# Out-of-bound indices for the empty slots of the expert blocks, with a bounds check on the gathers and scatters

**Profiler page.** One profiled execution on the slowest core, in us unless ns is written; L12 is line 12 of the kernel. 1 busy time (PEld: TensorE's weight loads), 2 busy tenths in 40 slices (PEclk: granted clock), 3 DMA queues, 4 the chain that ended last, 5 costly groups with the idle time before them and its releaser, 6 DMA issues.

```text
span 1347.7 us, 13887 instructions
## 1 busy us (share of the span) xinstructions
PE 1112.0 (83%) x5446; PEld 633.5 (47%) x5446; DVE 415.8 (31%) x859; ACT 271.3 (20%) x559; POOL 148.8 (11%) x175
## 2 busy tenths in 40 slices
PE   5999999996888778999799998699938978878440
PEld 3544555543677666666354558344423422222110
DVE  2001232323664756534421013133352111111105
ACT  2000366634332323210200003122100100000001
POOL 1000355501010100100200000000101111100003
PEclk9999999997998989999899998799968988889765
DMA  9211013101113211500644200653695999999346
GB/s 261 63 63 62 1 63 141 63 0 68 63 64 109 73 67 62 157 0 0 217 181 155 100 0 1 249 187 125 251 387 223 427 423 428 424 426 426 157 199 265
DMA packets 76099, 223.54 MB, mean 166 GB/s; under 512 B 18011, under 2 KB 27099, under 8 KB 67214
## 3 DMA queue, kind: packets, MB, share of 16 engines
q1 hardware_dynamic: 70388, 202.19, 39.4%
q0 software_dynamic: 5616, 20.45, 3.8%
q10 hardware_dynamic: 42, 0.17, 0.1%
HBM read 201.39 MB, written 21.40 MB: 165 GB/s over the span
## 4 chain that ended last, share of the span: by engine, by line
PE 58%; issue 17%; DMA 14%; DVE 7%; ACT 2%; POOL 1%; SPq 1%; POOLq 0%; DVEq 0%; ACTq 0%
PE bank L427 18%; PE bank L423 15%; DMA sb_ew2b<-w_expert 10%; PE bank L2149 5%; PE bank L1086 3%; PE bank L2173 2%; DMA sb_xg<-h_rows,sb_small 1%; PE bank L1626 1%; PE bank L1696 1%; DMA pair_rows<-sb_yb,sb_small 1%; PE bank L2136 1%; DMA sb_W<-cache_mem_v 1%; PE bank L733 1%; PE bank L1091 1%; PE bank L753 1%
## 5 line engine op out<-in xcount | busy, mean ns | idle before, releaser
L427 PE MATMUL bank<-sb_W,sb_act_a 128*128 128x512 f32 x480 | 218.5, 602 | 1.7 <-issue 1.0
L423 PE MATMUL bank<-sb_act_a,sb_W 128*128 128x512 f32 (+1 forms) x768 | 214.7, 438 | 1.3 <-DVE sb_act_a L355 1.3
L423 PEld LDWEIGHTS bank<-sb_act_a,sb_W 128*128 128x128 f32 x768 | 116.6, 192 | 93.8 <-issue 92.0
L427 PEld LDWEIGHTS bank<-sb_W,sb_act_a 128*128 128x128 f32 x480 | 88.5, 193 | 101.0 <-issue 99.4
L1086 PE MATMUL bank<-sb_x 128*128 128x128 f32 x512 | 69.5, 287 | 9.7 <-DVE sb_x L1475 6.2
L1086 PEld LDWEIGHTS bank<-sb_x 128*128 128x128 f32 x512 | 62.9, 197 | 16.4 <-DVE sb_x L1475 6.6
L2149 PE MATMUL bank<-sb_ew0a,sb_xgT 128*64 128x512 f32 x112 | 59.2, 689 | 9.4 <-DMA sb_ew0b<-w_expert 9.3
L2149 PE MATMUL bank<-sb_ew0b,sb_xgT 128*64 128x512 f32 x112 | 59.2, 689 | 0.0
L2234 DVE TENSOR_TENSOR sb_hid<-bank,sb_sg 128x256 f32<-128x256 f32 x17 | 7.2, 425 | 162.7 <-ACT sb_sg L2198 162.7
L427 PE MATMUL bank<-sb_W 128*128 128x512 f32 x128 | 56.0, 593 | 1.4 <-DVE sb_W L355 1.4
L2198 ACT ACTIVATE sb_sg<-bank 128x256 f32<-128x256 f32 x17 | 6.5, 385 | 245.2 <-PE bank L2149 245.2
(11 more groups left out here) (411 smaller groups left out, 1702.1 us busy)
## 6 DMA issues: line engine op xcount, KB each, us to landing
sb_W<-w_in SPq DMA_DIRECT2D x7, 2048.0 KB, 8.3
sb_ew0a<-w_expert SPq DMA_DIRECT2D x7, 2048.0 KB, 27.4
sb_ew0b<-w_expert SPq DMA_DIRECT2D x7, 2048.0 KB, 31.7
sb_ew1a<-w_expert SPq DMA_DIRECT2D x5, 2048.0 KB, 31.2
sb_ew1b<-w_expert SPq DMA_DIRECT2D x5, 2048.0 KB, 35.7
sb_ew2a<-w_expert SPq DMA_DIRECT2D x5, 2048.0 KB, 32.1
sb_ew2b<-w_expert SPq DMA_DIRECT2D x5, 2048.0 KB, 34.5
sb_W<-cache_diff_k SPq DMA_DIRECT2D x8, 1024.0 KB, 5.3
```

The costliest lines, as they stand in the source:

```text
L423: mm = nc.tensor.matmul(out[:, 0:cols.stop - cols.start], slot(unit)[:, c, m * P:(m + 1) * P], src[:, c, cols], start=c == 0, stop=c == KC ...
L427: mm = nc.tensor.matmul(out[:, :], src[:, c, ja * P:(ja + 1) * P], w, start=c == 0, stop=c == KC - 1)
```

**Starting point.**

| what | before |
|---|---|
| time, median of 3 runs (lowest to highest) | 1347.88 us (1343.88 to 1351.48) |
| the profiled execution's own time | 1349.51 us |
| its span in the profile | 1347.7 us |
| TensorE busy | 1112.0 us, 83% of the span |
| VectorE / ScalarE / GpSimd busy | 415.8 / 271.3 / 148.8 us |
| bytes moved by DMA | 223.54 MB, of which the software queue (GpSimd) 20.45 MB |
| scatters issued, one for each round | 17, mean 982 ns on GpSimd |
| first gather issued | 1009.1 us |
| last scatter issued | 1315.1 us |

**Computes.**

```python
N_GROUPS, E_PER_GROUP, N_EXPERTS, TOP_K, D_EXPERT = 4, 8, 32, 2, 256

def hier_moe(x, w_grp, b_grp, w_rt, b_rt, w_gate, w_up, w_down):   # x: (640, 1024), float32
    grp_prob = softmax(x @ w_grp + b_grp)
    g_top, g_idx = top_k(grp_prob, 1)                 # one group of 8 experts
    in_grp = (x @ w_rt + b_rt) of that group
    e_top, e_idx = top_k(in_grp, TOP_K)               # two experts inside it
    e_w = softmax(e_top) * g_top
    ...
    out = sum over the token's two experts e of
          e_w * ((silu(x @ w_gate[e]) * (x @ w_up[e])) @ w_down[e])
```

**Patch.** Both indirect DMAs get a bound, and an index beyond it is passed over instead of raising an error. The table of indices already held 1280 or more for an empty slot's pair. Two VectorE instructions that brought an empty slot's token index back into range are dropped, so that its index becomes 640 or more.

```diff
-            ts(over_f, pair_f, float(NPAIR), -float(NT * P), ALU.is_ge, ALU.mult).then_inc(r_dve.step("p3"), 1)
-            dve.wait_ge(r_dve["p3"], r_dve.after(0, "p3"))
-            tt(token_f, token_f, over_f, ALU.add).then_inc(r_dve.step("p4"), 1)
-            dve.wait_ge(r_dve["p4"], r_dve.after(0, "p4"))
             nc.vector.tensor_copy(token_all, token_f).then_inc(r_dve.step("token"), 1)
...
             def gather(r, col):
                 pool.sem_inc(s_go, 1)
-                pool.indirect_dma_start(xg[r][:, :], None, a["h_rows"], bass.IndirectOffsetOnAxis(col, 0)).then_inc(s_xg[r], 16)
+                pool.indirect_dma_start(xg[r][:, :], None, a["h_rows"], bass.IndirectOffsetOnAxis(col, 0),
+                                         bounds_check=NT * P - 1, oob_is_err=False).then_inc(s_xg[r], 16)
 
             def scatter(k, col):
                 pool.sem_inc(s_go, 1)
-                pool.indirect_dma_start(a["pair_rows"], bass.IndirectOffsetOnAxis(col, 0), yb[k][:, :], None).then_inc(s_y[k], 16)
+                pool.indirect_dma_start(a["pair_rows"], bass.IndirectOffsetOnAxis(col, 0), yb[k][:, :], None,
+                                         bounds_check=NPAIR - 1, oob_is_err=False).then_inc(s_y[k], 16)
```

More of the change, by code:

```diff
@@ L1820, in build_encoder_step @@
                       "dm A one pos cnt capq nover ends starts over own far slotv s1a s1 s2a s2 past duo spot as id0 id "
-                      "e0 e1 pf p1 p2 p3 p4 token pu cmp blk min tab0 tab cmp2 nr tabn w0 w1a w1 w2")
+                      "e0 e1 pf p1 p2 token pu cmp blk min tab0 tab cmp2 nr tabn w0 w1a w1 w2")
         s_route = sem("route_weights_loaded")
```

**Outcome.** Change in run time: -0.67%.

The changed kernel takes 1337.92 us (median of 7 runs, 1336.55 to 1342.1) beside 1346.64 us for the kernel before (7 runs). The ratio is 0.9933 with a 95% interval of 0.9918 to 0.9947, about 8.7 us faster. Of its profiled execution the own time is 1336.98 us and the span 1335.1 us.

What follows compares the result with a forecast made beforehand. The prediction took the DMA engines as the bound and summed 6.5 us (full-DMA stretch), 4 us (loop) and 0.4 us (two VectorE instructions) to 11 us, so 1337 us, range 1324 to 1349 us.

Steps and rivals of the forecast that it cites:

- DMA as the bound: Expert stage, 1055 to 1236 us: DMA engines busy throughout at 425 GB/s, TensorE working 147.22 of 181.00 us.
- 6.5 us as half of 12.7 us: Stretch of full DMA and edges: free passed-over rows would save 12.7 us; half counted because front engines keep their rows.
- 4 us from the loop: Loop's second-last scatter (11.29 us) and last gather (7.33 us): fewer rows shorten them by perhaps 4 us together.
- Two VectorE instructions, 0.4 us: The two dropped VectorE instructions were on the chain; dropping them gives 0.4 us.
- Balanced over the engines 1329 us: Whole kernel, row savings balanced over the DMA engines: gains of 12.7 + 6 + 0.4 us, so 1329 us.
- Front engines saving nothing, 1345 us: Whole kernel, if the engines owning the front of each expert's slots save nothing: about 1345 us.
- The slower case: Passed-over rows still occupy the queue; bounds test adds about 1 us per GpSimd issue: 1354 us; slower by over 0.5%: 0.08.

**Why the time was forecast rightly, and which step of the sum failed.**

**The cause.** The change gains 8.7 us because the DMA engines are the bound of the expert stage, and the rows of empty slots no longer take their time. It gains no more because the engines lose those rows unevenly: 41% of all rows are gone, but the busiest engine, by the deal inferred below, keeps 178 of 208. That it is the rows is shown by the kernel with bounds that no index exceeds, where all rows move: 1346.46 us, the time before (1346.64 us). That it is their place is shown by kernels that move the same number of rows: with an expert's pairs moved within its 64 slots so that they spread over the engines the kernel takes 1331.54 us, with the slots as the change leaves them 1337.92 us, and packed onto few engines 1346.86 us.

**DMA as the bound: right.** The prediction read the stage from 1055 to 1236 us as full DMA (425 GB/s, TensorE busy 147 of 181 us). After the change it still runs at 424 GB/s, and the weights of the last unrolled round land 5.7 us sooner after the first gather.

**The size of that gain, 6.5 us as half of 12.7 us: right, and for the stated reason; the half itself was a guess.** The prediction halved the gain because filled slots lie at the front of each expert's 64 and an engine that owns the front keeps its rows. It did not work out how many such an engine keeps, so it is luck that the half came within 0.8 us of the 5.7 us. The trace names no engine, so the deal is inferred. Take engine 8*(p div 64) + (p div 4) mod 8 for slot p, the 22 to 71 pairs per expert that these inputs route, and 26 transfers in the stretch and at its end (the gathers of rounds 4 to 15, the scatters of rounds 0 to 13, counted from 0), each with eight slots to an engine, at 0.162 us a row (14.8% of 16 engines' 181 us for 10.86 MB in 4 KB rows):

| filled slots | rows of the busiest engine, of 208 | gain by that count | weights landed sooner by | time |
|---|---|---|---|---|
| packed | 208 | 0 us | 0.1 us | 1346.86 us |
| as the change has them | 178 | 4.9 us | 5.7 us | 1337.92 us |
| spread | 143 | 10.5 us | 9.3 us | 1331.54 us |

The last scatter of these is issued as those weights land and the last gather some 16 us behind them; without the two the counted gains are 0, 4.5 and 9.6 us. Two other deals do not fit. With eight neighbouring slots to an engine the change itself would have gained nothing in this stretch (208 rows). With every sixteenth slot to an engine the changed kernel would be the best of the three (147 rows against 158 and 158). The Trainium skill, "DMA: Bandwidth & Descriptors", section "The descriptor swizzle", states the deal used here for a transfer to 128 partitions; the three runs agree with it to about 1 us for gathers and scatters by index.

The price does not show round by round: through the stretch the DMA share stays at 1.01. It shows at the end, as a slide of the share from 0.92 to 0.38 (0.64 to 0.45 for 20 us when packed). That fits light engines that take up the next loads ahead of the others, as three weight buffers allow, until the loads run out; no view shows it engine by engine.

**4 us from the loop: wrong, 1.1 us.** This is the step that failed. The prediction took the second-last scatter and the last gather to shorten with their rows. The scatter went from 11.29 to 10.65 us and the gather from 7.33 to 6.76 us. Rows hardly set them: by the deal the busiest engine has 6, 5 and 8 rows of that scatter as the change has it, spread and packed, and the scatter took 10.65, 10.66 and 10.89 us. It shares the engines with a weight load of 6 MB that is issued within 2 us of it. Before, the 128 rows of this scatter took 11.29 us beside that load, and the 128 rows of the last scatter, with no load beside it, took 3.81 us. The last gather lands with the load. In the changed kernel the load's last piece was issued at 1267.99 us and landed 17.1 us later (the last number):

```profile
sb_ew0b<-w_expert SPq DMA_DIRECT2D x1, 1024.0 KB, 17.1
```

So the load ended at 1285.1 us and the gather at 1285.24 us; it took 6.17 us even in the spread order, with 13 rows left and at most one on an engine. The prediction had named this load as a cap and counted 4 us all the same.

Another 1.1 us came behind the loop (32.60 to 31.46 us), where the sum had nothing. It is not shown to be the change's: with bounds that no index exceeds, where every row moves, this tail took 31.32 us. So the parts are 5.7 + 1.1 + 0.4 us that go with the rows and the two instructions, and 1.1 us that may vary from execution to execution, where the prediction had 6.5 + 4 + 0.4. The predicted 1337 us was met as closely as it was partly by luck: the gain was 8.7 us where the sum had 10.9 us, and the kernel before measured 1.2 us lower in the comparison (1346.64 us) than the 1347.88 us it started from.

**Two VectorE instructions, 0.4 us: right.** From the first VectorE instruction behind the index table's matmuls to the first gather the kernel before takes 2.59 us, the changed one 2.23 us.

**The bounds it gave.** "Balanced over the engines 1329 us" is the spread order's 1331.54 us. Its loop gave 5.9 us of the 6 us that this bound had for it (63.58 to 57.67 us), its weights landed 9.3 us sooner where the bound had 12.7 us. By the deal it is not quite balanced: the busiest engine keeps 143 rows where an even share would be 128. The clock takes some back too: the last unrolled round's 32 matmuls took 8.81 us there, against 7.11 us with the slots as the change leaves them. TensorE had been busy 3.78 of the 7 us before, waiting for weights, and in the 9 us that followed the granted clock was 0.81, a mix of the two levels (0.50 is 1.2 GHz, 1.00 is 2.4 GHz). "Front engines saving nothing, 1345 us" is the packed order's 1346.86 us; with the prediction's own 4 and 0.4 us left in, that sum would be 1343.5 us, and the packed loop gave nothing (63.37 us). The slower case, an issue longer by 1 us for the bounds test, did not come: with bounds that no index exceeds the issue took 1.00 us instead of 0.98 us and the kernel 1346.46 us.

That the first gather of the changed kernel came 4.8 us earlier in the profile is no part of the gain. In the kernel with bounds alone it came 1.9 us earlier than before and in the packed one 4.3 us later, and both have the time of the kernel before.

**What to carry to other kernels.**

When a change takes bytes out of a stage that is bound by DMA, ask which engines lose them: here the same bytes gone were worth nothing, 8.7 us or 15 us, by where the padding lay in the tile. Place the filled slots so that every engine's share shrinks alike; here the order of the slots, one constant, was worth another 6 us. And look for a large load beside a small transfer before counting on the small one's size: here a gather that followed a 6 MB load landed within 0.7 us of the load's end in every kernel, with 128 rows or with 13.

**What the runs showed of the hardware that was not expected.**

A row that is passed over stays a packet. The count of packets is 76099 with and without it, and the 1792 rows turn up as packets under 512 B. It costs almost nothing: in the stretch of full DMA the software queue's share fell from 14.8% to 9.7% while its bytes fell from 10.86 to 6.44 MB. At 0.162 us a row, 1572 rows are 255 of the 264 us that its 2880 packets took there, which leaves, as an estimate, 10 ns or less for each of the other 1308.

The engines seem to drift apart by more than a round. In the packed order the DMA share stood between 0.64 and 0.45 for some 20 us at the end, after it had been full from 1059 to 1240 us (421 GB/s), with rounds some 17 us apart.
